# Token rows that carry their token number through an expert dispatch on eight cores

**Trace summary.** One profiled execution on the slowest core, in us unless ns is written; L12 is line 12 of the kernel. 1 busy time (PEld: TensorE's weight loads), 2 busy tenths in 40 slices (PEclk: granted clock), 3 DMA queues, 4 the chain that ended last, 5 costly groups with the idle time before them and its releaser, 6 DMA issues.

```text
span 978.4 us, 15216 instructions; the slowest of 8 cores (922.1 to 978.4 us)
## 1 busy us (share of the span) xinstructions
PE 748.4 (76%) x4982; PEld 414.8 (42%) x4982; DVE 443.7 (45%) x1030; ACT 344.2 (35%) x568; POOL 195.4 (20%) x253
## 2 busy tenths in 40 slices
PE   0489999999896889689699868331698979995552
PEld 0235555565443345344244535211454535552531
DVE  1214323456484465265165355143254545553486
ACT  1535455334573052262261441231122223332341
POOL 4200000010000010510610520604154323333000
PEclk9789999999987999899899979755699979998775
DMA  9999654679999593379379788362999978994955
GB/s 174 209 216 206 119 123 85 119 102 160 277 322 214 170 126 81 113 91 152 113 101 126 210 67 128 102 91 59 160 184 221 231 256 250 297 322 153 278 199 206
DMA packets 67317, 166.68 MB, mean 170 GB/s; under 512 B 18801, under 2 KB 31985, under 8 KB 63906
## 3 DMA queue, kind: packets, MB, share of 16 engines
q0 software_dynamic: 26752, 69.32, 41.9%
q1 hardware_dynamic: 40482, 96.33, 34.3%
HBM read 164.71 MB, written 65.39 MB: 235 GB/s over the span
## 4 chain that ended last, share of the span: by engine, by line
PE 54%; DVE 14%; DMA 13%; issue 9%; ACT 4%; another core or an unknown queue 2%; SPq 1%; POOL 1%; DVEq 1%; ACTq 0%; POOLq 0%
PE ps_all L480 18%; DMA yrows<-yrow,sidt 6%; PE ps_all L984 5%; DMA w1b<-w_in 4%; PE ps_all L1153 4%; PE ps_all L1138 4%; PE ps_all L1140 3%; PE ps_all L808 3%; PE ps_all L666 3%; PE ps_all L963 2%; PE ps_all L969 2%; DVE xb L775 2%; DVE x2b L1246 1%; PE ps_all L1127 1%
## 5 line engine op out<-in xcount | busy, mean ns | idle before, releaser
L480 PE MATMUL ps_all<-hT,w1b 128*128 128x448 bf16 (+1 forms) x800 | 151.3, 349 | 11.6 <-DMA w1b<-w_in 10.1
L480 PE MATMUL ps_all<-hT,wg 128*128 128x448 bf16 (+1 forms) x640 | 132.8, 362 | 20.2 <-issue 20.2
L480 PEld LDWEIGHTS ps_all<-hT,w1b 128*128 128x128 bf16 x800 | 78.0, 99 | 76.8 <-issue 17.9
L480 PEld LDWEIGHTS ps_all<-hT,wg 128*128 128x128 bf16 x640 | 64.4, 102 | 79.8 <-issue 29.9
L1163 POOL DMA_INDIRECT yrows<-yrow,sidt x64 | 64.5, 1008 | 139.1 <-DVE hE L1130 67.3
L957 ACT ACTIVATE sig<-ps_all 128x448 bf16<-128x448 f32 (+1 forms) x64 | 32.3, 513 | 136.0 <-PE ps_all L480 89.0
L1153 PE MATMUL ps_all<-wC,aT 128*104 128x512 bf16 x256 | 67.7, 395 | 16.3 <-ACT yrow L1158 11.2
L917 POOL DMA_INDIRECT xslots<-hrow,six x38 | 36.2, 954 | 187.4 <-ACT hrow L916 179.3
L1158 ACT ACTIVATE yrow<-ps_all 104x512 bf16<-104x512 f32 x64 | 38.1, 597 | 81.3 <-PE ps_all L1153 45.4
L984 PE MATMUL ps_all<-merged,wo 128*128 128x448 bf16 (+1 forms) x320 | 60.2, 348 | 8.4 <-DVE merged L976 4.8
L987 DVE SCALAR_TENSOR_TENSOR xb<-ps_all,modT_sb,xb 128x448 f32<-128x448 f32 (+1 forms) x40 | 25.6, 641 | 75.9 <-remote 37.0
(11 more groups left out here) (214 smaller groups left out, 1153.4 us busy)
## 6 DMA issues: line engine op xcount, KB each, us to landing
xslots<-hT SPq DMA_DIRECT2D x4, 3328.0 KB, 14.5
xsb<-xslots SPq DMA_DIRECT2D x16, 832.0 KB
ring<-w_ada POOLq DMA_DIRECT2D x24, 512.0 KB, 7.8
wpre<-w POOLq DMA_DIRECT2D x21, 512.0 KB, 19.4
gat<-yrows SPq DMA_DIRECT2D x36, 224.0 KB, 8.5
xs<-xT SPq DMA_DIRECT2D x4, 1792.0 KB, 16.9
xb<-xT SPq DMA_DIRECT2D x4, 1792.0 KB, 9.8
x2s<-xb SPq DMA_DIRECT2D x8, 896.0 KB, 7.3
```

Of the source, the lines that this page charges most:

```text
L480: S.add(PE, lambda e: [e.matmul(PS(bank, P.n), wt[:, kc, j * 128:(j + 1) * 128], h_[:, kc, :], start=(kc == 0), stop=(kc == NDC - 1)) for ...
```

**Timings so far.**

- median of 3 runs: 985.43 us (982.64 to 990.49)
- profiled execution, its own time: 980.14 us
- its span (slowest core): 978.4 us
- span of the cores: 922.1 to 978.4 us
- PE busy: 748.4 us (76%)
- DVE busy: 443.7 us (45%)
- ACT busy: 344.2 us (35%)
- POOL busy: 195.4 us (20%)
- chain that ended last: PE 54%, DVE 14%, DMA 13%, issue 9%

**Reference program.**

```python
h = rmsnorm(x) * (1 + sc1) + sh1
b_a, c_a, h_a, v_b, g_b, mg_a, mg_b = split(h @ w_in)
y_a = (b_a * causal_conv3(c_a * h_a)) @ w_out_a
y_b = silu(layernorm(causal_conv31(v_b * sigmoid(g_b)))) @ w_out_b
x = x + gt1 * ((sigmoid(mg_a) * y_a + sigmoid(mg_b) * y_b) @ w_o)
h2 = rmsnorm(x) * (1 + sc2) + sh2
g = argmax(h2 @ w_group)                      # one of 4 groups
top2 = top_k(h2 @ w_expert within g, 2)       # 2 of its 4 experts
x = x + gt2 * sum(weight_e * (silu(h2 @ w1_e) * (h2 @ w3_e)) @ w2_e for e in top2)
y = rmsnorm(x)                                # and the new conv states
```

**Patch.** A row now has 1,056 elements in place of 1,024; behind the token's values it carries two floats, NT plus the token number and the slot of its first choice. Fill rows carry 1e6 in the first float. The number list, its scatters and its load are gone: for each expert two VectorE operations compare the carried first slot with the slot that the row lies in, and subtract NT where they agree, which gives the output row. The four fills come from a tile of their own and are issued in stage one, with a key each, where they were issued at the start of stage two and chained. There are four row buffers for three. The load of the next pass's tokens for the residual is issued behind the output projection and waits for the store of this pass's residual.

```diff
+XW = 1056
-    xs_d = nc.dram_tensor("xslots", [NE * CAP, D], BF16).ap()
+    xs_d = nc.dram_tensor("xslots", [NE * CAP, XW], BF16).ap()
-    sid_d = nc.dram_tensor("slotid", [NE * CAP, 1], U32).ap()
+        ft = al("ft", [128, XW], BF16, off=aX)
+        op(DVE, lambda e: e.memset(ft[:], 0.0), [], ["ft"], "ft0")
+        op(DVE, lambda e: e.memset(ft[:, D:D + 4].bitcast(F32), 1.0e6), ["ft"], ["ft"], "ft1")
+        def xs_fill(q):
+            src = ft[:].unsqueeze(1).to_broadcast([128, NE * CAP // 512, XW])
+            S.add(SP, lambda e: [e.dma_start(out=xs_d[q * NE * CAP // 4:(q + 1) * NE * CAP // 4, :].rearrange("(p t) d -> p t d", p=128), in_=src)],
+                  reads=["ft"], writes=[("xsi", q)], dma=("xsinit", q), ndma=1, name="xs_init")
...
+            if P.idx >= 1:
+                xs_fill(P.idx - 1)
...
-        hrow = [al("hrow%d" % i, [128, 1024], BF16, off=o_) for i, o_ in enumerate((aE, aE + 2048, aD + 34560))]
+        hrow = [al("hrow%d" % i, [128, XW], BF16, off=o_, keys=["hrow%d" % i, "hrid%d" % i]) for i, o_ in enumerate((aX, aX + 2 * XW, aD + 34560, aE))]
...
             def rows_out(tile):
-                r = gt % 3
+                r = ti
-                op(ACT, lambda e: e.activation(out=hrow[r][0:rows, :], in_=pv[0:rows, :], func=AF.Copy), [("ps", bank)], ["hrow%d" % r], "row_ev")
+                op(ACT, lambda e: e.activation(out=hrow[r][0:rows, 0:D], in_=pv[0:rows, :], func=AF.Copy), [("ps", bank)], ["hrow%d" % r], "row_ev")
+                op(DVE, lambda e: e.tensor_copy(hrow[r][0:rows, D:D + 4].bitcast(F32), idp[0:rows, gt, :]), ["idp", ("ids", P.idx)], ["hrid%d" % r], "row_id")
...
-            def ids_out(tile):
-                ti, rows, gt, c0 = tile
-                S.add(POOL, lambda e: [e.indirect_dma_start(
-                    out=sid_d[:, :], out_offset=bass.IndirectOffsetOnAxis(ap=six[k][0:rows, gt:gt + 1], axis=0),
-                    in_=tok[0:rows, NTT * k + gt:NTT * k + gt + 1], in_offset=None, bounds_check=bound["r"], oob_is_err=False) for k in range(2)],
...
-        def load_x2in(P):
+        def load_x2in(P, after=()):
             b = 1 - P.idx % 2
-            dma(SP, ("ld_xr", P.idx), xb[b][:, :, 0:P.n], blk_of(xT_d, P), writes=x2k(b), name="ld_xr%d" % P.idx)
+            dma(SP, ("ld_xr", P.idx), xb[b][:, :, 0:P.n], blk_of(xT_d, P), reads=after, writes=x2k(b), name="ld_xr%d" % P.idx)
...
-                for q in range(4):
-                    xs_fill(q)
...
                 run_all(n2["rows"])
-                run_all(n2["ids"])
+            out_proj(P, Fill(n2["weights"] if P.idx else []))
             if P.idx + 1 < NP_:
-                load_x2in(PASSES[P.idx + 1])
-            out_proj(P, Fill(n2["weights"] if P.idx else []))
+                load_x2in(PASSES[P.idx + 1], [("x2d", P.idx, 0), ("x2d", P.idx, 1)])
...
         def ex_T(ex, qs=range(4)):
+            if 0 in qs:
+                iv = xsb[xb_][:, :, D:D + 4].bitcast(F32)
+                op(DVE, lambda e: e.scalar_tensor_tensor(frs[0:TP, :], iv[:, :, 1], float(-ex * CAP), cst[0:TP, C_GRD:C_GRD + 4], ALU.add, ALU.is_equal), xk + ["cst"], ["frs"], "frs")
+                op(DVE, lambda e: e.scalar_tensor_tensor(sid[0:TP, ex, :], frs[0:TP, :], float(-NT), iv[:, :, 0], ALU.mult, ALU.add), xk + ["frs"], ["sid%d" % ex], "sid")
...
-        S.add(SP, lambda e: [e.dma_start(out=sidt[0:TP, :, :], in_=sid_d.rearrange("(e p t) o -> p e (t o)", e=NE, t=4))],
-              reads=[("ids", gt) for gt in range(NTT)], writes=["sidt"], dma="ld_sid", ndma=1, name="ld_sid")
```

More of the change, by code:

```diff
@@ L43 @@
 C_TOK = 116
-NC_ = 154
+C_GRD = 135
+NC_ = 139
+XW = 1056
 CAP = 416
@@ L287, in build_program @@
         six = [al("six%d" % k, [128, NTT], U32, keys=[("slot", k, i) for i in range(NP_)]) for k in range(2)]
-        tok = al("tok", [128, 2 * NTT], U32)
-        sidt = al("sidt", [128, NE, 4], U32)
+        idp = al("idp", [128, NTT, 2], F32, keys=["idp"] + [("ids", i) for i in range(NP_)])
+        sid = al("sid", [128, NE, 4], U32, keys=["sid%d" % i for i in range(NE)])
+        frs = al("frs", [128, 4], F32)
+        aX = take(2 * 2 * XW)
+        ft = al("ft", [128, XW], BF16, off=aX)
         ovf = al("ovf", [128, 1], F32)
@@ L322, in build_program @@
         cT = al("cT_sb", [128, NDC, NQ], F32, off=gH[0])
-        zid = al("zid", [128, NE * 4], F32, off=gH[1])
-        ziu = al("ziu", [128, NE * 4], U32, off=gH[2])
         aR = take(4096)
@@ L407, in build_program @@
         S.add(DVE, lambda e: [e.memset(ua[:, :, :, 0:1], 0.0)], writes=["ua_halo"], name="zeros")
-        op(DVE, lambda e: e.memset(zid[:], 1.0e6), [], ["zid"], "zid")
-        op(DVE, lambda e: e.tensor_copy(ziu[:], zid[:]), ["zid"], ["ziu"], "ziu")
-        op(DVE, lambda e: e.tensor_copy(tok[:], cst[:, C_TOK:C_TOK + 2 * NTT]), ["cst"], ["tok"], "tok")
+        op(DVE, lambda e: e.memset(ft[:], 0.0), [], ["ft"], "ft0")
+        op(DVE, lambda e: e.memset(ft[:, D:D + 4].bitcast(F32), 1.0e6), ["ft"], ["ft"], "ft1")
+        op(DVE, lambda e: e.tensor_copy(idp[:, :, 0], cst[:, C_TOK:C_TOK + NTT]), ["cst"], ["idp"], "tok")
         op(DVE, lambda e: e.tensor_copy(identB[:], identF[:]), ["identF"], ["identB"], "identB")
@@ L563, in build_program @@
         dma(SP, "ld_wr", wr_sb[:].rearrange("p a b -> p (a b)"), wr_d[:, :], writes=["wr_sb"], name="ld_wr")
-        dma(SP, "ld_zid", sid_d.rearrange("(a b) o -> a (b o)", b=NE * 4), ziu[0:TP, :], reads=["ziu"], writes=["idz"], name="st_zid")
         dma(SP, "ld_w2t", w2t[:].rearrange("p a b -> p (a b)"), w2t_d[:, :], writes=["w2t_sb"], name="ld_w2t")
@@ L893, in norm2 @@
                 dv(lambda e, mm=mm: e.tensor_tensor(tt, mm, sft, ALU.mult), [K("m%d" % (k + 1)), K("sf")], [K("tt")], "r_ms")
-                dv(lambda e: e.tensor_reduce(sl, tt, AX.X, ALU.add), [K("tt")], [K("sl")], "r_sl")
-                dv(lambda e, k=k: e.tensor_copy(six[k][:, g0:g1], sl), [K("sl")], [("slot", k, P.idx)], "r_ix")
+                sk, ss_ = (("ids", P.idx), idp[:, g0:g1, 1]) if k == 0 else (K("sl"), sl)
+                dv(lambda e, ss_=ss_: e.tensor_reduce(ss_, tt, AX.X, ALU.add), [K("tt")], [sk], "r_sl")
+                dv(lambda e, k=k, ss_=ss_: e.tensor_copy(six[k][:, g0:g1], ss_), [sk], [("slot", k, P.idx)], "r_ix")
             out["slots"] = ops
@@ L919, in rows_out @@
                     in_=hrow[r][0:rows, :], in_offset=None, bounds_check=bound["r"], oob_is_err=False) for k in range(2)],
-                    reads=["hrow%d" % r, ("slot", 0, P.idx), ("slot", 1, P.idx), "xsinit"], writes=[("xs", gt)], dma=("scat", r), ndma=2, name="scatter")
-            def ids_out(tile):
-                ti, rows, gt, c0 = tile
-                S.add(POOL, lambda e: [e.indirect_dma_start(
-                    out=sid_d[:, :], out_offset=bass.IndirectOffsetOnAxis(ap=six[k][0:rows, gt:gt + 1], axis=0),
-                    in_=tok[0:rows, NTT * k + gt:NTT * k + gt + 1], in_offset=None, bounds_check=bound["r"], oob_is_err=False) for k in range(2)],
-                    reads=["tok", ("slot", 0, P.idx), ("slot", 1, P.idx), "idz"], writes=[("ids", gt)], dma=("ids", gt % 4), ndma=2, name="id_scatter")
-            out["ids"] = [lambda t_=t_: ids_out(t_) for t_ in P.tiles]
+                    reads=["hrow%d" % r, "hrid%d" % r, ("slot", 0, P.idx), ("slot", 1, P.idx), ("xsi", 0), ("xsi", 1), ("xsi", 2), ("xsi", 3)], writes=[("xs", gt)], dma=("scat", r), ndma=2, name="scatter")
             out["rows"] = [lambda t_=t_: rows_out(t_) for t_ in P.tiles]
@@ L1001, in build_program @@
         wC = [al("wC%d" % i, [128, 2, D], BF16, off=woff[i][2]) for i in range(NWS)]
-        xsb = [al("xsb%d" % i, [TP, 4, 1024], BF16, off=o_, unit=1024) for i, o_ in enumerate((aU, aU + 8192, aD))]
+        xsb = [al("xsb%d" % i, [TP, 4, XW], BF16, off=o_, unit=XW) for i, o_ in enumerate((aU, aU + 8 * XW, aD))]
         hE = [al("hE%d" % i, [128, NDC, CAP], BF16, off=aE + 6656 * i, unit=2 * CAP) for i in range(2)]
@@ L1035, in load_expert @@
                 reads=after, writes=["wA%d" % slot, "wB%d" % slot, "wC%d" % slot], dma=("wexp", slot), ndma=3, name="ld_ex%d" % ex)
+        for i in range(3):
+            op(DVE, lambda e, i=i: e.memset(hrow[i][:, D:XW], 0.0), [], ["hrid%d" % i], "hrid0")
         op(DVE, lambda e: e.memset(rt["L"][:], 0.0), [], [("rt", "L")], "L0")
@@ L1070, in build_program @@
             else:
+                if P.idx == 1:
+                    op(DVE, lambda e: e.memset(hrow[3][:, D:XW], 0.0), [], ["hrid3"], "hrid0")
                 n2 = norm2(PASSES[P.idx - 1])
@@ L1120, in ex_T @@
             b, xb_ = ex % 2, ex % 3
+            if 0 in qs:
+                iv = xsb[xb_][:, :, D:D + 4].bitcast(F32)
+                xk = [("xsb%d" % xb_, t) for t in range(4)]
+                op(DVE, lambda e: e.scalar_tensor_tensor(frs[0:TP, :], iv[:, :, 1], float(-ex * CAP), cst[0:TP, C_GRD:C_GRD + 4], ALU.add, ALU.is_equal), xk + ["cst"], ["frs"], "frs")
```

(9 more changed lines are left out.)

**Estimate beforehand.** The prediction took TensorE stalls behind stage two's number scatters as the cost to win: 985.4 - 28 (stalls) + 4 (fills) + 2 (VectorE) = 963 us; it predicted 961 us, range 932 to 986.

**After the run.** Run time went down by 4.8%.

The kernel after takes 937.29 us (median of 4, 935.5 to 938.58); the kernel before 986.03 us (median of 4, 982.64 to 990.49). The ratio is 0.9515, 95% interval 0.9484 to 0.9547: 4.85% faster; the medians are 48.7 us apart. The forecast was 961 us, 24 us faster (its sum gave 963).

What follows compares the result with a forecast made beforehand.

Steps and rivals of the forecast that it cites:

- the holes behind the scatters: Stage two, passes 1 to 4: TensorE without matmul after the row and number scatters, 42.8 us in all; most should go.
- the size of the holes: 7.8, 9.3, 8.1 and 17.7 us without matmul in passes 1 to 4; two thirds of 42.8 us return, 28 us.
- The reason given for the holes: Stage two: instruction fetch, or something like it, held up behind small 4-byte writes in the DMA queues.
- Fills in stage one: Three fills at once meet weight loads and the remap queue while TensorE is saturated; charged 4 us.
- VectorE's work for the experts: Expert part: two small VectorE operations for each expert, charged 2 us.
- The later token loads and the fourth row buffer: Stage two: loads come tens of microseconds before use; the buffer's removed ScalarE wait ends inside the same stretches; nothing added.
- The strongest way to the other side: Row scatters cause the stalls, nothing returns, fills delay stage one's weights and remap by 15 us: 1,002 us; slower by over 1%: 0.08.

**Why the direction was right and the size was half.**

**Main cause.** The 38 scatters of token numbers held up the compute engines on one of the two dies by some 10 us in each of passes 1 to 4, and the slowest core sets the time. Their removal is what made nearly all of the 48.7 us. Put back alone into the changed kernel they took it to 998.98 us in the median and 978.0 in the execution that was profiled (kernel before, beside it, 982.71), with 57.5 us of unnamed waits in VectorE's residual additions on a core of the slow die and none listed on the other. With the numbers carried in the rows but the fills and token loads back in their old places the kernel took 941.98 us.

**What was right.** The forecast took the holes behind the scatters, in which TensorE did little work, as the thing to win, and named the number scatters. That held.

**The step that failed: the size of the holes.** The forecast added up the time without matmul in four windows of core 5, 42.8 us, and let two thirds of it return, 28 us, the row scatters keeping the rest. The passes got shorter by 9.7, 10.7, 11.1 and 10.4 us, 41.9 in all. That this is close to 42.8 is chance, because time without matmul is not what the holes cost:

- Part of it was no hole. A core of the other die, with the same scatters and no unnamed waits, had 19.0 us without matmul in the same windows, 13.3 of them in the last, where the pass ends. The kernel after still has 21.5, 15.7 of them there.
- Part of the cost was left out. In the first two windows the 75 matmuls that ran took 17.19 and 16.75 us at a granted clock of 0.80. At the rate after (131 in 24.63 us, 134 in 25.25, clock 1.00) they would have taken some 14 us each time. By this estimate about 3 us a pass went into slower matmuls, which the count of empty time doesn't hold.

The row scatters kept little: with them alone one hole is left on the path, 6.36 us of VectorE in the last pass, where the output projection is shortest. A core of the other die sizes the term better: the passes of core 0 took 65.0, 64.8, 62.0 and 45.6 us with the same scatters, 43.3 us less in all than those of core 5, and it ended at 927.2 us, in the trace of the kernel before.

**The reason given for the holes fell.** They were put down to writes of four bytes. Scatters of 512 bytes at the same places gave the same holes (49.3 us of unnamed waits), and so did four-byte writes 2 KB apart (10.19 us in one pass). The Trainium skill, "DMA: Bandwidth & Descriptors", section Specifications, has it that below 512 bytes a transfer is done by read-modify-write. If that were the harm, rows of 512 bytes would have been free of it, and here they weren't; whether the four-byte writes were done so, no run shows. What the engines wait for in a hole isn't named by the profile ("remote", "issue"). Where the extra scatters follow the row scatters, VectorE's wait in pass 1 ends 4.2 to 4.3 us behind the issue of the last of them. Instruction fetch as the reason of the holes stays unshown.

**Fills in stage one, charged 4 us.** They cost nothing: the wide convolution began at 221.87 us, 221.82 before, with DMA twice as busy. They gave some 4 us back, which the forecast had ruled out: the first output projection starts at 320.67 us in place of 324.68, and 3.2 us of it is the transfer of the convolution's output, which lands in 2.55 us in place of 5.77. By the first row scatter 1.5 us of it is left.

**VectorE's work for the experts, charged 2 us.** From the first output scatter to the end the kernel takes 1.5 us more, which fits; no run has these operations alone, and the longer rows are in it too.

**The later token loads and the fourth row buffer, charged nothing.** With the loads and the fills put back the kernel took 941.98 us, beside 937.29, so the two hold some 5 us at most by these medians. The buffer alone was in no run; it was there when the scatters came back, and saved nothing then.

**The strongest way to the other side** was that the row scatters make the holes, and the fills delay stage one: 1,002 us. The row scatters may make the 6.36 us that are left, which no run shows, and no more; the fills delayed nothing.

**Open.** Why one die alone has the unnamed waits, and what the extra scatters fill up. With the scatters put back some 15 us later in passes 1 to 3, TensorE still had 8.1, 5.2 and 11.3 us without matmul in three windows around them, and a core of the other die 2.6, 2.6 and 4.7, so a burst of sixteen is not the whole reason. Whether it takes indirect transfers is open too: plain transfers of the same bytes took the kernel to 1005.66 us, with VectorE waiting 43.3 us for late residual stores on the slowest core, and 22.3 us unnamed.

**What to carry to other kernels.**

Where the slowest core sets the time, lay a core of the other die beside it before a stall is sized: here the same program without the stall stood in the same trace. Take two such cores at least: of the four here, two had a trouble of their own, late stores. A small scatter beside a large one need not be free because it is small: here 448 bytes apiece cost some 10 us a pass; if the large row can carry the small number in its tail, the second scatter goes, and two short operations at the reader replace it. A fill or a preparation that waits for nothing fits where the main engine is saturated and the transfers are half idle, not in front of a queue that must soon send on what the next stage waits for.

**What the hardware did unexpectedly.**

Eight more transfers a pass, of 0.94 us each on GpSimd, nearly stopped three engines of a core for about 10 us, on one die only, though their data are 448 bytes apiece. The size and the spread of the rows did not matter: unnamed waits of 57.5 us with four-byte rows side by side, 43.4 with them 2 KB apart, 49.3 with rows of 512 bytes. In the holes of the kernel before TensorE started a matmul only every 1.46 us (409.02, 410.48 and 411.94 us, each of 0.53 us), with nothing named that it waited for.

Apart from the holes, four-byte writes to one compact list slow other stores that run beside them. On the slowest cores the residual stores land in 7.3 us before (up to 13.9 on others), 3.8 after, 6.4 with the list put back (4.7 to 9.9 over the cores), 3.6 with its entries 2 KB apart, 4.0 with rows of 512 bytes, and 26.1 when plain transfers write it. With the same list written later, when the stores of passes 1 to 3 are done, they land in 3.7 to 4.5 us. So that harm goes with the packing of small writes, and the holes don't.
